# Decode scores one turn earlier, biases and window keys loaded in parts, and zeros written by ScalarE in a one-core transformer step

## The edit

The scores of key chunk c move from the slot of unit c+1 to that of unit c, so that chunk 15 comes before the transposes, and the first half of the key sums (`key_half(0)`) comes a unit earlier. The sync queue now loads all of chunk 2; the decode biases and the window keys, one load each before, are split and issued by POOL's queue behind its halves of chunks 3 to 9; three merge weights go behind chunks 4, 6 and 8. The zeros of the wide probability tiles are written by ACT in four pieces (copy with scale 0) in place of one POOL memset; the smaller memset of POOL comes earlier. On ACT the window rows are now moved after the second exponential and no longer ahead of it.

```diff
             load_chunk(sp, range(4), 1, kv_in)
-            load_chunk(sp, range(2), 2, kv_in)
-            for n in range(W_MRG + MRG_EARLY, W_MRG + MRG_EARLY + PGRING):
-                weight(n)
+            load_chunk(sp, range(4), 2, kv_in)
             for c in range(KEY_SETS, 2 * NB):
                 load_chunk(sp, range(2), c, kv_in)
+                if c in (4, 6, 8):
+                    weight(W_MRG + MRG_EARLY + (c - 4) // 2)
...
-            pool.dma_start(biasd, ...).then_inc(biasd_in, 16)
-            pool.dma_start(bias_n, a["bias_n"]).then_inc(biasd_in, 16)
-            pool.dma_start(win_k, ...).then_inc(winpg_in, 16)
...
-            for c in range(2, 2 * NB):
+            for c in range(KEY_SETS, 2 * NB):
                 load_chunk(pool, range(2, 4), c, kvp_in)
+                if c < 5:
+                    pool.dma_start(biasd[:, c - 3, :], ...).then_inc(biasd_in, 16)
+                if c == 5:
+                    pool.dma_start(bias_n, a["bias_n"]).then_inc(biasd_in, 16)
+                if 6 <= c < 6 + NB // 2:
+                    pool.dma_start(win_k[:, two, :], ...).then_inc(winpg_in, 16)
...
             load_values(pool, (1, 3), 0)
+            pool.wait_ge(kv_used[2], 5)
+            pool.wait_ge(o_sb, 4 * NPAIR)
+            pool.memset(big[:, 2626:3906], 0.0).then_inc(padz_sb, 1)
             load_values(pool, (3,), 1)
-            pool.wait_ge(kv_used[2], 5)
             pool.dma_start(win_v, ...).then_inc(winv_in, 16)
-            pool.memset(big[:, 2626:3906], 0.0).then_inc(padz_sb, 1)
-            pool.wait_ge(win_mm, 1)
-            pool.memset(big[:, 12288:16384], 0.0).then_inc(padz_sb, 1)
...
                     pages_to_rows(lambda g: rows_of[:, :, g, :], lambda b: by_page[:, :, b, :])
+                if i == 1:
                     act.wait_ge(kev_sb, 3)
                     pages_to_rows(lambda g: pw[:, g * P:(g + 1) * P], lambda b: win_page[:, b, :])
+                    act.wait_ge(win_mm, 1)
+                if i % 2:
+                    at = 12288 + i // 2 * 2048
+                    for c in range(2):
+                        nc.scalar.activation(big[:, at + c * 1024:at + (c + 1) * 1024]..., ident..., ACT.Copy, scale=0.0).then_inc(zero_sb, 1)
...
                 if c == 0:
+                    pe.wait_ge(proj_sb, T_MRG + 2 + MRG_EARLY)
                     pe.wait_ge(qbd_sb, 1)
...
                 rows_to_columns(u, u % 4)
-                if u:
-                    decode_scores(u - 1)
+                decode_scores(u)
                 values(u, u // 4, u % 4)
...
             last.then_inc(oT_mm, 1)
-            decode_scores(15)
...
                 weigh(u, u // 4, u % 4)
-                if u == NB:
+                if u == NB - 1:
                     key_half(0)
...
-            dve.wait_ge(padz_sb, 2)
+            dve.wait_ge(zero_sb, 2)
             dve.wait_ge(pdt_mm, 2)
             into_strips(big[:, 12288:14336], ps[:, 7, :])
+            dve.wait_ge(zero_sb, 4)
             dve.wait_ge(pdt_mm, 3)
             into_strips(big[:, 14336:16384], ps[:, 2, :])
+            dve.wait_ge(padz_sb, 1)
```

More of the change, by code:

```diff
@@ L403, in hybrid_layer @@
         vp_used = [sem(f"vp_used{q}") for q in range(4)]
-        padz_sb = sem("padz_sb")
+        padz_sb, zero_sb = sem("padz_sb"), sem("zero_sb")
         qbd_sb, ez_sb, sd_mm = (sem(n) for n in ("qbd_sb", "ez_sb", "sd_mm"))
@@ L618, in _ @@
             pool.wait_ge(w_used, W_MRG)
-            pool.dma_start(biasd, a["bias_d"].rearrange("p (m k) -> p m k", m=2)).then_inc(biasd_in, 16)
-            pool.dma_start(bias_n, a["bias_n"]).then_inc(biasd_in, 16)
-            pool.dma_start(win_k, a["win_kT"].rearrange("b p k -> p b k")).then_inc(winpg_in, 16)
             pool.wait_ge(proj_sb, T_MRG + 2)
@@ L635, in _ @@
             pool.engine_nop().then_inc(qbd_sb, 1)
-            for c in range(2, 2 * NB):
+            for c in range(KEY_SETS, 2 * NB):
                 load_chunk(pool, range(2, 4), c, kvp_in)
+                if c < 5:
+                    pool.dma_start(biasd[:, c - 3, :], a["bias_d"].rearrange("p (m k) -> p m k", m=2)[:, c - 3, :]).then_inc(biasd_in, 16)
+                if c == 5:
+                    pool.dma_start(bias_n, a["bias_n"]).then_inc(biasd_in, 16)
+                if 6 <= c < 6 + NB // 2:
+                    two = slice(2 * (c - 6), 2 * (c - 5))
+                    pool.dma_start(win_k[:, two, :], a["win_kT"].rearrange("b p k -> p b k")[:, two, :]).then_inc(winpg_in, 16)
             load_values(pool, (1,), 1)
             load_values(pool, (1, 3), 0)
+            pool.wait_ge(kv_used[2], 5)
+            pool.wait_ge(o_sb, 4 * NPAIR)
+            pool.memset(big[:, 2626:3906], 0.0).then_inc(padz_sb, 1)
             load_values(pool, (3,), 1)
-            pool.wait_ge(kv_used[2], 5)
             pool.dma_start(win_v, a["win_vr"].rearrange("b p c -> p b c")).then_inc(winv_in, 16)
-            pool.memset(big[:, 2626:3906], 0.0).then_inc(padz_sb, 1)
-            pool.wait_ge(win_mm, 1)
-            pool.memset(big[:, 12288:16384], 0.0).then_inc(padz_sb, 1)
             for b in range(2, NB):
@@ L841, in _ @@
                     pages_to_rows(lambda g: rows_of[:, :, g, :], lambda b: by_page[:, :, b, :])
+                if i == 1:
                     act.wait_ge(kev_sb, 3)
                     pages_to_rows(lambda g: pw[:, g * P:(g + 1) * P], lambda b: win_page[:, b, :])
+                    act.wait_ge(win_mm, 1)
+                if i % 2:
+                    at = 12288 + i // 2 * 2048
+                    for c in range(2):
+                        nc.scalar.activation(big[:, at + c * 1024:at + (c + 1) * 1024].rearrange("p (n k) -> p n k", k=P),
+                                             ident.unsqueeze(1).broadcast_to([P, 8, P]), ACT.Copy, scale=0.0).then_inc(zero_sb, 1)
             for i in range(done, MRG_AHEAD):
@@ L1222, in decode_scores @@
                 held, turn = c % KEY_SETS, c // KEY_SETS
-                pe.wait_ge(kv_in[held], 32 * (turn + 1) + (32 if held < 2 else 0))
-                if c > 1:
-                    pe.wait_ge(kvp_in[held], 32 * (turn if held < 2 else turn + 1))
+                pe.wait_ge(kv_in[held], 32 * (turn + 2))
+                if turn:
+                    pe.wait_ge(kvp_in[held], 32 * turn)
                 f, l = b == 0, b == NB - 1
@@ L1272, in _ @@
             mm(ps[0:ROWS, 4, 72:75], gz[:, :], cst[0:24, C_B24:C_B24 + 3], start=True, stop=True).then_inc(sd_mm, 1)
-            pe.wait_ge(winpg_in, 16)
+            pe.wait_ge(winpg_in, 16 * (NB // 2))
             for b in range(NB):
@@ L1813, in key_half @@
                 mo, se = ps[:, (5, 7)[half], :], ps[:, 6, half * 256:(half + 1) * 256].rearrange("p (b k) -> p b k", b=2)
-                dve.wait_ge(biasd_in, 32)
+                dve.wait_ge(biasd_in, 48)
                 own.loose(v.tensor_reduce(small[:, 48 + 2 * half:50 + 2 * half], mo.rearrange("p (n k) -> p n k", k=256), AXX, ALU.add))
```

## What the kernel has to compute

```
proj = x @ w_in                              # queries, keys, values, gates, merge gates
# prompt: 16 units (4 head pairs x compressed, selected, window, MoBA)
s = q @ k.T * scale + bias;  o = softmax(s) @ v
# decode: one query per sequence, keys of 8 pages (MoBA, NSA selected), a window of 512, compressed keys
s_cmp, s_sel, s_win, s_moba = q @ k.T * scale + bias
moba: drop the worst of 4 past blocks (mean score);  sel: drop the worst of the blocks (from softmax(s_cmp))
o = gates * softmax(s) @ v  for each branch
m = sigmoid(gA) * (oA @ w_branch_a) + sigmoid(gB) * (oB @ w_branch_b);  h = LN1(alpha*x + m @ w_out)
y = LN2(alpha*h + PEER(h))                   # PEER: gather of rows of peer_u, peer_v by top-k indices
```

## Baseline

| what | value |
|---|---|
| median of 3 runs | 1039.04 us (1038.93 to 1040.19) |
| profiled execution, its own time | 1036.36 us |
| span of the profile | 1034.7 us, mean granted clock 0.964 |
| busy: PE, DVE, ACT, POOL | 856.4, 608.4, 415.6, 424.2 us |
| chain that ended last | DMA 38%, PE 37%, DVE 9%, issue 7%, ACT 7%, POOL 2% |
| largest part of the chain | gathers of PEER rows, 36% of the span |
| HBM | 376 GB/s over the span |

### Profiler output for the unedited kernel

How to read it: one execution, slowest core, us unless ns; L and a number is a source line. 1 busy time by engine, 2 the same in 40 slices (tenths; PEclk the granted TensorE clock), 3 DMA queues, 4 the chain that set the end, 5 groups by cost and what they waited for, 6 DMA issues and landing times.

```text
span 1034.7 us, 15811 instructions
## 1 busy us (share of the span) xinstructions
PE 856.4 (83%) x4621; PEld 463.7 (45%) x4621; DVE 608.4 (59%) x1574; ACT 415.6 (40%) x1258; POOL 424.2 (41%) x448
## 2 busy tenths in 40 slices
PE   8999989979999986698877766767788877778776
PEld 6886566666687852253333323122333122222222
DVE  0002267570024788778777667687886577767665
ACT  1233144441001544753553544434434443443643
POOL 3320122232200644555455434355545565556540
PEclk9999999989999998899998999789999999999999
DMA  8985598899996899999999999999999999999993
GB/s 324 333 296 200 207 389 301 292 332 354 380 393 216 317 417 418 419 419 419 418 420 419 419 419 419 415 421 418 406 421 418 421 420 420 412 421 409 419 419 149
DMA packets 78284, 386.16 MB, mean 373 GB/s; under 512 B 9090, under 2 KB 17802, under 8 KB 44100
## 3 DMA queue, kind: packets, MB, share of 16 engines
q0 software_dynamic: 46320, 309.65, 73.5%
q1 hardware_dynamic: 27236, 69.77, 18.8%
q10 hardware_dynamic: 4656, 5.86, 1.6%
HBM read 382.20 MB, written 7.23 MB: 376 GB/s over the span
## 4 chain that ended last, share of the span: by engine, by line
DMA 38%; PE 37%; DVE 9%; issue 7%; ACT 7%; POOL 2%; DVEq 0%; POOLq 0%; SPq 0%; ACTq 0%
DMA big<-peer_uv,idx_r 36%; PE ps L1081 8%; PE ps L1144 4%; PE ps L1561 4%; DVE big L2175 4%; PE ps L1543 3%; PE ps L1118 3%; PE ps L1363 2%; POOL big L690 2%; PE ps L1335 1%; PE ps L1386 1%; PE ps L1230 1%; PE ps L1419 1%; ACT kv_n L927 1%; DMA ring<-pack_kv 1%
## 5 line engine op out<-in xcount | busy, mean ns | idle before, releaser
L690 POOL DMA_INDIRECT big<-peer_uv,idx_r x264 | 330.2, 1251 | 318.9 <-PE ps L1543 150.1
L2175 DVE CUSTOM_DVE_ANT_0 big<-big,x_n 128x1024 f32<-128x1024 f32 x256 | 312.1, 1226 | 140.3 <-DMA big<-peer_uv,idx_r 136.2
L1561 PE MATMUL ps<-big,kv_n 128*128 128x512 f32 x512 | 252.2, 627 | 72.0 <-ACT kv_n L927 70.2
L1543 PE MATMUL ps<-big,kv_n 64*64 64x512 f32 x1024 | 151.2, 681 | 77.2 <-ACT kv_n L927 76.5
L1561 PEld LDWEIGHTS ps<-big,kv_n 128*128 128x128 f32 x512 | 91.2, 194 | 232.5 <-ACT kv_n L927 154.5
L920 ACT ACTIVATE gel<-dots 128x1 f32<-128x1 f32 x262 | 52.9, 202 | 315.7 <-DVE dots L2175 313.9
L927 ACT ACTIVATE kv_n<-cst,wts 128x128 f32<-128x128 f32 (+1 forms) x262 | 104.4, 399 | 8.5
L1543 PEld LDWEIGHTS ps<-big,kv_n 64*64 64x64 f32 x1024 | 30.2, 141 | 155.6 <-ACT kv_n L927 144.5
L925 ACT ACTIVATE wts<-gk,gel 128x1 f32<-128x1 f32 (+1 forms) x254 | 74.9, 295 | 27.3 <-ACT gel L920 8.0
L1081 PE MATMUL ps<-xT_r,ring 128*128 128x264 f32 x352 | 80.6, 393 | 5.1 <-DMA xT_r<-xT 5.1
L1081 PEld LDWEIGHTS ps<-xT_r,ring 128*128 128x128 f32 x352 | 68.0, 194 | 17.3 <-DMA ring<-wall 5.5
(11 more groups left out here) (423 smaller groups left out, 1120.8 us busy)
## 6 DMA issues: line engine op xcount, KB each, us to landing
ring<-wall SPq DMA_DIRECT2D x50, 512.0 KB, 7.7
ring<-pack_kv SPq DMA_DIRECT2D x42, 320.0 KB, 5.1
ring<-pack_kv POOLq DMA_DIRECT2D x34, 320.0 KB, 5.6
big<-pack_cmp POOLq DMA_DIRECT2D x42, 128.0 KB, 4.1
pg_r<-pack_kv SPq DMA_DIRECT2D x16, 320.0 KB, 5.7
pg_r<-pack_kv POOLq DMA_DIRECT2D x16, 320.0 KB, 5.8
big<-peer_uv,idx_r POOLq DMA_INDIRECT x264, 14.6
big<-wall SPq DMA_DIRECT2D x2, 2048.0 KB, 12.0
```

Source lines behind the costliest of these rows:

```text
L690: pool.indirect_dma_start(uv_rows[:, slot, :], None, a["peer_uv"], off).then_inc(uv_in[slot], 16)
L1543: last = mm(ps[to:to + HD, 4 + half, :], at[tokens, tokens], row[tokens, c * 512:(c + 1) * 512], start=start, stop=stop, tile_position=(ha ...
L1561: return mm(ps[:, 4 + 2 * tt + c, :], at, row, start=False, stop=stop)
L2175: v.tensor_tensor_reduce(out=uv_rows[:, slot, 0:D], in0=uv_rows[:, slot, 0:D], in1=hrow, scale=1.0, scalar=0.0, op0=ALU.mult, op1=ALU.add, ...
```

## Measured

The kernel needs nearly the same time, 0.32% more.

| what | before | changed |
|---|---|---|
| median | 1038.32 us (14 runs, 1036.28 to 1040.56) | 1041.47 us (14 runs, 1039.94 to 1044.09) |
| ratio to before, 95% interval | | 1.0032 (1.0024 to 1.0041) |
| span of the profile | 1034.7 us | 1042.3 us |
| mean granted clock | 0.964 | 0.952 |
| HBM over the span | 376 GB/s | 374 GB/s |

What follows compares the result with a forecast made beforehand. PE was taken to bound the kernel where the change acts. Gains of 1.3 + 1.7 + 4.4 + 1.7 = 9.1 us, less 2.5 us in the value stage, gave 6.6 us: 1032.4 us, between 1028 and 1037.

Steps and rivals of the forecast that it cites:

- the attention loop: Loop ahead of the transposes: 1.3 us from earlier scores and 1.7 us from a vanished key chunk wait, together 3.0 us won.
- the value stage: Decode value matmuls behind the softmaxes: started some 9 us earlier, PE meets pages or merge weights not yet landed; 2.5 us lost.
- the scores of chunk 0 fill a wait of 1.4 us: Attention loop, unit 0: chunk 0's scores fill PE's wait and chunk 15's leave the path behind the transposes; about 1.3 us won.
- The wait of 1.7 us for a key chunk: Attention loop: the wait behind a burst of biases, window keys and weights should go once these come later in parts; 1.7 us.
- The strongest way to the other side: Attention loop: key chunks collide with the parts, PE waits some 1.5 us in six units, about 1042 us; slower had chance 0.07.
- The decode softmaxes: Softmax stage: PE's 4.4 us wait for DVE's last scaling goes, and the merge tile behind it runs 1.7 us faster.

## Afterwards

### Why the prediction was wrong

The forecast was 1032.4 us, 6.6 us faster; the kernel became 3.2 us slower. Two terms failed: the attention loop, which was to win 3.0 us and lost 4.4, and the value stage, which was to take 2.5 us back and took 9.4. Going through the steps:

- *In unit 0 of the attention loop the scores of chunk 0 fill a wait of 1.4 us.* Right: the wait fell to 0.2 us, and chunk 0 was scored at 134.5 us in place of 138.6. With most of the other waits gone (next item), the loop did end 2.3 us earlier than before.
- *The wait of 1.7 us for a key chunk goes when biases, window keys and weights come later in parts.* That wait went, and larger ones came: 1.3 us for chunk 5 and 3.4 us for chunk 7. Chunk 6 brings 1.3 MB of pages, 0.5 MB of window keys and 0.5 MB of merge weight, chunk 8 the same, and chunk 7 all but the weight, so 1.8 to 2.4 MB a unit; a unit takes 4.4 us and the DMA engines moved 391 to 396 GB/s there, which is 1.7 MB a unit. The bytes could have fitted elsewhere: 92 GB/s were moved from 120 to 130 us and 294 to 320 GB/s from 180 to 200 us. With the window keys moved four chunks later and nothing else changed, the loop's chunk waits fell to 0.7 us, the transposes behind it came 6.7 us earlier, and the kernel took 1037.14 us (before, measured beside it: 1037.09 us), ratio 0.9994 against the change's 1.0032.
- *The strongest way to the other side: key chunks collide with those parts.* Right in kind, but slower had a chance of only 0.07, and that its time (1042 us) came out close is luck. It was priced as six waits of 1.5 us, 9 us in the loop, on top of a value stage that takes 2.5 us back. What happened was two waits of 4.7 us together and a fall of the clock, to 0.50 from 168 to 176 us; the value stage did the rest. The forecast had no price for the clock at all. What waits and clock cost together is shown by the run with the window keys later: 4.0 us less of chunk waits brought the transposes forward by 6.7 us. The loop lost 4.4 us, where 3.0 us were to be won, 7.4 us off.
- *The decode softmaxes win 4.4 us of PE's wait for DVE and 1.7 us of slow clock.* Right: the wait went, the merge tile behind it fell from 5.50 to 3.83 us, and the stage was 7.3 us shorter, more than forecast. The two parts named as its cause also held. ACT's 2.5 us of window rows moved behind the second exponential. The DVE operation on 64x14 elements took 0.23 us and no longer 3.25, once no memset of POOL ran beside it.
- *The value stage behind takes 2.5 us back.* Right in kind, as PE met pages and a merge weight not yet landed, and wrong in size: it took back 9.4 us, 6.9 us more than forecast and more than all that the softmax stage won. The 2.5 us were not worked out from any bytes. The window values of 2 MB and ten weights of 0.5 MB are issued when the softmaxes are under way, and the pages of sequence 2 can only be asked for once PE starts on sequence 0. The window values were issued 20.2 us ahead of the first value matmul before, and 12.9 us ahead of it after (220.4 to 233.3). So the backlog was no longer worked off when the pages were asked for: PE waited 6.3 us, and the rest of the 9.4 us is about what the clock at 0.66 from 250 to 260 us cost. The shortage is one of a moment: there are two page buffers, so a late PE also asks late for the next pages, and from 263 to 268 us the DMA engines moved 8 GB/s.

The main cause of the measured outcome is therefore DMA time, missing in two places, the attention loop and the start of the value stage, just when PE wanted the bytes, and each shortage costs more than its wait, as the clock falls behind it. ScalarE's zeros and the later window rows alone won 7.2 us in the softmax stage, gave 8.2 us back in the value stage, and the kernel took 1038.31 us (1038.4 us before), ratio 0.9998: nothing was left of the 3.6 us (4.4 + 1.7 - 2.5) that the forecast gives this part. With the window keys later, and seven eighths of the window values (1.8 MB) left out, both shortages are gone: the value stage takes 59.7 us as before, and the kernel takes 1030.35 us (1037.09 us before), ratio 0.9928. So the gains that the forecast named are real, and what was missed is that the bytes could not land in time for them. Most of the net loss is the loop's: with the loads in parts and the earlier scores, but without the shorter softmax stage, the value stage had no wait for DMA, and the kernel still took 1040.75 us, 2.4 us more than before.

The earlier scores and the loads in parts are also tied to each other. With scores earlier and loads as before, PE waited 5.9 us for one chunk and the kernel took 1045.86 us; with loads in parts alone it took 1042.5 us, with one chunk wait of 3.1 us and the lower clock in two places. The cut of the window values was not tried on the kernel before; its value stage has no wait for DMA that the cut could remove.

### What to carry to other kernels

A stage with no DMA wait and DMA engines 0.95 to 1.0 busy, like the value stage here, may have no time to give at its start: compare the bytes that are issued between its trigger and its first use with the time that will be left once the stage before is shorter. Spread loads over slices by the rate still free in each, read from the windows, and not over a run of neighbours. Price the waits at more than their length, because of the lowered clock behind them: here 6.3 us of waits lengthened the value stage by 9.4 us, and 4.0 us less of chunk waits gave 6.7 us back in the loop. A wait of 1 to 2 us mostly cost only itself, but not always: behind one of 1.4 us the clock fell in one kernel and not in another.

### What the runs showed of the hardware

PE's clock did not fall after waits of 1.7 us (kernel before) or 1.3 us (changed kernel); it fell after each of 3.1, 3.4 and 5.9 us in the attention loop. But the length of the wait alone does not tell: with the loads in parts alone the clock was at 0.50 from 138 to 141 us, 2.4 us after a wait of 1.4 us for DVE, and the kernel before has the same wait and kept 1.00; no run shows why. The decode score matmuls of 592 to 618 ns before reach 1062 ns behind the 3.4 us wait, and the clock from 168 to 176 us is 0.50, the lower level of 1.2 GHz in place of 2.4. The page "TensorE: Matmul & The Clock Gate" of the Trainium skill, section "HAM oscillation — how this bites in real kernels", tells of a kernel whose waits for DMA send the array back to the lower clock, so that its next tiles start slow; the falls behind the waits for DMA in these traces agree.

A DVE operation on 64x14 elements lasted 3.25 us while POOL's memset of 4.06 us ran, and ended with it (both at 222.1 us); without the memset it took 0.23 us. The scaling of 128x1025 elements, beside POOL's memsets as well, fell from 1.49 to 0.76 us. In two other kernels both times went with the memsets again: 0.23 and 0.76 us with ScalarE's zeros and the later window rows alone, 3.25 and 1.48 us with the loads in parts and the earlier scores. A reduction over the same 64x14 elements took 0.15 us beside the memset, so not every DVE operation is held up. The page "SBUF — State Buffer" of the Trainium skill, section "SBUF: two separate sides", says that DVE, in its two-port modes, and GpSimd share one pair of ports under an exclusive lock that is held for a whole instruction; the timelines agree. The same is seen beside one of POOL's DMA issues: a DVE operation on 64x14 elements took 0.65 us in the changed kernel, against 0.23 before, and ended at 221.32 us together with POOL's issue of the window values (220.42 to 221.32).
